# All taps of the long convolution in the mixer stage, three channel tiles by turns

**Profiler page.** How to read it: one execution, slowest core, us unless ns; L and a number is a source line. 1 busy time by engine, 2 the same in 40 slices (tenths; PEclk the granted TensorE clock), 3 DMA queues, 4 the chain that set the end, 5 groups by cost and what they waited for, 6 DMA issues and landing times.

```text
span 962.8 us, 13491 instructions
## 1 busy us (share of the span) xinstructions
PE 953.2 (99%) x4878; PEld 814.2 (85%) x4878; DVE 725.7 (75%) x841; ACT 423.5 (44%) x523; POOL 104.4 (11%) x128
## 2 busy tenths in 40 slices
PE   9999999999999999999999999999999999999997
PEld 7888888888888888888888888899889989989985
DVE  5458888889888898886585434589986886796698
ACT  5433333333333322224365332367735745754674
POOL 1100000001000001113200000131102111111111
PEclk9999999999999999999999999999999999999999
DMA  6323322232232222223235333558999679778964
GB/s 246 97 90 118 107 93 93 88 113 93 92 109 87 88 78 95 89 88 132 87 98 209 110 106 108 200 146 206 277 258 236 191 188 249 183 190 259 252 189 131
DMA packets 39483, 141.26 MB, mean 147 GB/s; under 512 B 4496, under 2 KB 4624, under 8 KB 39440
## 3 DMA queue, kind: packets, MB, share of 16 engines
q1 hardware_dynamic: 30912, 110.27, 32.8%
q0 software_dynamic: 7712, 27.27, 15.4%
q10 hardware_dynamic: 816, 3.15, 0.9%
HBM read 136.47 MB, written 4.19 MB: 146 GB/s over the span
## 4 chain that ended last, share of the span: by engine, by line
PE 97%; DVE 2%; issue 1%; ACT 0%; POOL 0%; DVEq 0%; POOLq 0%
PE ps L1543 26%; PE ps L1547 26%; PE ps L1545 26%; PE ps L1706 6%; PE ps L1708 6%; PE ps L1710 6%; PE ps L1617 1%; PE ps L1647 1%; PE ps L1586 1%; DVE w_lo L1026 1%; DVE end L1382 0%; DVE wide L1377 0%; DVE wide L1394 0%; PE ps L1645 0%; DVE wide L1375 0%
## 5 line engine op out<-in xcount | busy, mean ns | idle before, releaser
L1543 PE MATMUL ps<-a_hi,w_hi 128*128 128x512 f32 x576 | 225.7, 392 | 0.0
L1545 PE MATMUL ps<-a_lo,w_hi 128*128 128x512 f32 x576 | 224.2, 389 | 0.0
L1547 PE MATMUL ps<-a_hi,w_lo 128*128 128x512 f32 x576 | 224.1, 389 | 0.0
L1026 DVE TENSOR_TENSOR w_lo<-raw,w_hi 128x1024 fp32r<-128x1024 f32 x124 | 153.2, 1238 | 91.5 <-ACT w_hi L662 91.1
L662 ACT ACTIVATE w_hi<-raw 128x1024 fp32r<-128x1024 f32 x124 | 130.2, 1056 | 192.3 <-PE ps L1547 119.3
L1102 DVE SCALAR_TENSOR_TENSOR conf<-glu,cols,conf (+1 forms) x240 | 186.9, 779 | 27.5 <-DVE conf L1102 26.4
L1543 PEld LDWEIGHTS ps<-a_hi,w_hi 128*128 128x128 f32 x576 | 108.2, 188 | 22.6 <-issue 0.5
L1547 PEld LDWEIGHTS ps<-a_hi,w_lo 128*128 128x128 f32 x576 | 108.1, 188 | 22.7
L1545 PEld LDWEIGHTS ps<-a_lo,w_hi 128*128 128x128 f32 x576 | 108.2, 188 | 22.5 <-issue 0.5
L1026 DVE TENSOR_TENSOR w_lo<-glu,w_hi 128x1024 fp32r<-128x1024 f32 x56 | 67.6, 1222 | 34.9 <-ACT w_hi L662 34.7
L1543 PE MATMUL ps<-w_hi,h_hi 128*128 128x512 f32 x224 | 87.9, 392 | 0.2
(11 more groups left out here) (171 smaller groups left out, 1611.0 us busy)
## 6 DMA issues: line engine op xcount, KB each, us to landing
raw<-units_in SPq DMA_DIRECT2D x142, 512.0 KB, 3.3
glu<-units_in SPq DMA_DIRECT2D x26, 512.0 KB, 6.9
glu<-units_in POOLq DMA_DIRECT2D x26, 512.0 KB, 8.3
raw_d<-units_in POOLq DMA_DIRECT2D x24, 512.0 KB, 6.7
raw_v<-units_in SPq DMA_DIRECT2D x16, 512.0 KB, 6.3
raw_d<-units_in SPq DMA_DIRECT2D x8, 512.0 KB, 6.3
conf<-x_in SPq DMA_DIRECT2D x4, 512.0 KB, 4.6
conf<-x_in ACTq DMA_DIRECT2D x1, 2048.0 KB, 7.8
```

Of the source, the lines that this page charges most:

```text
L1026: return nc.vector.tensor_tensor(dst, src, hi, ALU.subtract)
L1543: nc.tensor.matmul(ps[:, bank, :], left_hi, right_hi, start=first, stop=False, skip_group_check=on_top)
L1545: nc.tensor.matmul(ps[:, bank, :], left_hi, right_lo, start=False, stop=False, skip_group_check=on_top)
L1547: return nc.tensor.matmul(ps[:, bank, :], left_lo, right_hi, start=False, stop=final, skip_group_check=on_top)
```

**Timings so far.**

| | before |
|---|---|
| median of 3 runs | 965.51 us (963.89 to 967.35) |
| span of the profiled execution | 962.8 us |
| TensorE busy | 953.2 us, 99% |
| VectorE busy | 725.7 us, 75% |
| ScalarE busy | 423.5 us, 44% |
| GpSimd busy | 104.4 us, 11% |
| taps of the long convolution (L1102) | 240, busy 186.9 us, idle before them 27.5 us |
| share of the chain of waits that ended last | PE 97%, DVE 2% |

**Task.**

```python
def causal_dwconv(x, w):
    k, c = w.shape
    return lax.conv_general_dilated(
        x, w[:, None, :].astype(x.dtype), window_strides=(1,), padding=[(k - 1, 0)],
        dimension_numbers=("NWC", "WIO", "NWC"), feature_group_count=c)

y_a = a_b * causal_dwconv(a_c * a_h, conv_a_w)                       # 3 taps
y_c = causal_dwconv(c_a * jax.nn.sigmoid(c_g), conf_dw_w) + conf_dw_b   # 31 taps
y_c = jax.nn.silu(layer_norm(y_c, conf_ln_g, conf_ln_b))
merged = (jax.nn.sigmoid(g_a) * (y_a @ w_branch[0])
          + jax.nn.sigmoid(g_c) * (y_c @ w_branch[1])
          + jax.nn.sigmoid(g_s) * (y_s @ w_branch[2]))
```

**Change tried.** Taps are laid out by a table of steps. Each step of a tile's period names, in order, taps of the tile itself (`OWN`), of the tile before it (`NEXT`) and of the tile before that (`LATE`). A tile still has 30 taps on VectorE: 15 `OWN`, 9 `NEXT`, 6 `LATE`, so that from tile 2 on a period holds 30 of them where it held 21. Each tap waits for the previous tap of its own tile. The gate stage keeps only those that are left over for tiles 6 and 7, in its first two pairs. GpSimd's sums wait for the counts that answer to this order.

```diff
-TAPS_OWN = (4, 4, 3, 4)
-TAPS_NEXT = (3, 3)
-N_OWN, N_NEXT = sum(TAPS_OWN), sum(TAPS_NEXT)
-N_LATE = CONF_K - 1 - N_OWN - N_NEXT
+OWN, NEXT, LATE = "own", "next", "late"
+TAP_STEPS = ((LATE, NEXT, LATE, NEXT, LATE), (LATE, NEXT, LATE, NEXT, LATE),
+             (OWN, NEXT, OWN, NEXT, OWN, OWN), (OWN, OWN, NEXT, OWN, OWN), (OWN, NEXT, OWN, OWN),
+             (OWN, NEXT, OWN, OWN, OWN))
+BEHIND = {OWN: 0, NEXT: 1, LATE: 2}
...
+LAST_TAPS = ((NEXT, LATE, NEXT, LATE, NEXT, LATE, NEXT), (LATE, NEXT, LATE, NEXT, LATE, NEXT, NEXT, NEXT))
...
-                pool.wait_ge(conf_tap, KT * (N_OWN + N_NEXT) + N_LATE * (j + 1))
+                pool.wait_ge(conf_tap, taps_done(j))
...
+            def conf_one(tile, k, before):
+
+                if before is not None:
+                    dve.wait_ge(conf_tap, before)
+                nc.vector.scalar_tensor_tensor(
+                    out=conf[:, tile, :], in0=glu[:, tile, k:k + SEQ],
+                    scalar=cols[:, tile, COL_CONF + k:COL_CONF + k + 1], in1=conf[:, tile, :],
+                    op0=ALU.mult, op1=ALU.add).then_inc(conf_tap, 1)
...
+                def taps(step):
+                    for kind in TAP_STEPS[step]:
+                        if kind not in kinds:
+                            continue
...
+                        conf_one(j.times(1, -BEHIND[kind]), FIRST_TAP[kind] + n, before)
 
                 after(u)
                 split_lo(u.plus(RING))
-                taps_next(0)
+                taps(0)
...
                 split_lo(u.plus(1 + RING))
-                taps_next(1)
+                taps(1)
...
-                taps_own(0)
+                taps(2)
...
-                taps_own(1)
+                taps(3)
...
-                taps_own(2)
+                taps(4)
...
-                taps_own(3)
+                taps(5)
...
-            with dve.Fori(0, KT // 2) as i:
+            for b in range(2):
+                u = Count(U_GATE + 2 * b)
+                after(u)
+                split_lo(u.plus(RING))
+                if b == 0:
+                    last_taps(0)
+                else:
+                    very_last_taps(0, N_LATE // 2)
+                add_branch(u, Count(b), Count(b), b, first=True)
+                split_lo(u.plus(1 + RING))
+                if b == 0:
+                    last_taps(1)
+                else:
+                    very_last_taps(N_LATE // 2, N_LATE - N_LATE // 2)
+            with dve.Fori(0, KT // 2 - 1) as i:
                 for b in range(2):
-                    u = Count(U_GATE + 2 * b, i, 4)
-                    j = Count(b, i, 2)
+                    u = Count(U_GATE + 4 + 2 * b, i, 4)
+                    j = Count(2 + b, i, 2)
                     after(u)
                     split_lo(u.plus(RING))
-                    here = N_LATE // 2
-                    base = KT * (N_OWN + N_NEXT)
-                    conf_taps(j.times(1), 1 + N_OWN + N_NEXT, here,
-                              lambda n: j.times(N_LATE, base + n))
                     add_branch(u, j, j, b, first=True)
                     split_lo(u.plus(1 + RING))
-                    conf_taps(j.times(1), 1 + N_OWN + N_NEXT + here, N_LATE - here,
-                              lambda n: j.times(N_LATE, base + here + n))
```

More of the change, by code:

```diff
@@ L191, with taps_before, taps_done @@
 LAST_PRODUCT = {(1, 0): 2, (1, 1): 6, (0, 1): 7, (0, 0): 4}
-TAPS_OWN = (4, 4, 3, 4)
-TAPS_NEXT = (3, 3)
-N_OWN, N_NEXT = sum(TAPS_OWN), sum(TAPS_NEXT)
-N_LATE = CONF_K - 1 - N_OWN - N_NEXT
+OWN, NEXT, LATE = "own", "next", "late"
[3 more added lines that the diff above has]
+BEHIND = {OWN: 0, NEXT: 1, LATE: 2}
+ORDER_OF_TAPS = tuple(kind for step in TAP_STEPS for kind in step)
+N_OWN, N_NEXT, N_LATE = (ORDER_OF_TAPS.count(kind) for kind in (OWN, NEXT, LATE))
+FIRST_TAP = {OWN: 1, NEXT: 1 + N_OWN, LATE: 1 + N_OWN + N_NEXT}
+assert N_OWN + N_NEXT + N_LATE == CONF_K - 1
+PER_PERIOD = CONF_K - 1
+SHORT = 2 * PER_PERIOD - (2 * N_OWN + N_NEXT)
+LAST_TAPS = ((NEXT, LATE, NEXT, LATE, NEXT, LATE, NEXT), (LATE, NEXT, LATE, NEXT, LATE, NEXT, NEXT, NEXT))
+def taps_before(j):
+    return PER_PERIOD * j - SHORT if j >= 2 else N_OWN * j
+def taps_done(j):
+    if j + 2 < KT:
+        last = max(n for n, kind in enumerate(ORDER_OF_TAPS) if kind == LATE)
+        return taps_before(j + 2) + last + 1
+    return taps_before(KT) + N_NEXT + N_LATE * (j - KT + 3)
 BLOCKS = ((0, 0), (1, 0), (2, 0), (0, 1), (1, 1), (2, 1), (3, 0), (3, 1))
@@ L1094, in _ @@
             dve.wait_ge(pads_ready, 2)
[L1096 to L1105, removed]
@@ L1107, in mix_tile @@
-            def mix_tile(u, j, b, first):
-                tile = j.times(1)
[L1110 to L1127, removed]
+            def conf_one(tile, k, before):
[5 more added lines that the diff above has]
+                    op0=ALU.mult, op1=ALU.add).then_inc(conf_tap, 1)
@@ new lines, in mix_tile, with place_of, so_far @@
+            def mix_tile(u, j, b):
+                tile = j.times(1)
+                made = {OWN: 0, NEXT: 0, LATE: 0}
+                kinds = [kind for kind in (OWN, NEXT, LATE) if BEHIND[kind] <= j.first]
+                period = [kind for kind in ORDER_OF_TAPS if kind in kinds]
+                def place_of(kind, n):
+                    return [at for at, other in enumerate(period) if other == kind][n] + 1
+                def so_far(n):
+                    return j.times(PER_PERIOD, n - SHORT) if j.first >= 2 else N_OWN * j.first + n
+                def taps(step):
+                    for kind in TAP_STEPS[step]:
+                        if kind not in kinds:
+                            continue
+                        n = made[kind]
+                        made[kind] += 1
+                        if n:
+                            before = so_far(place_of(kind, n - 1))
+                        elif kind == OWN:
+                            before = None
+                        else:
+                            after_it = 0 if kind == NEXT else ORDER_OF_TAPS[::-1].index(NEXT)
+                            before = so_far(-after_it)
+                        conf_one(j.times(1, -BEHIND[kind]), FIRST_TAP[kind] + n, before)
@@ L1186, in _, with last_taps, very_last_taps @@
             for b in range(2):
-                mix_tile(Count(U_MIX + PER_TILE * b), Count(b), b, first=b == 0)
+                mix_tile(Count(U_MIX + PER_TILE * b), Count(b), b)
             with dve.Fori(0, KT // 2 - 1) as i:
                 for b in range(2):
[L1190 to L1193, removed]
+                    mix_tile(Count(U_MIX + PER_TILE * (2 + b), i, 2 * PER_TILE), Count(2 + b, i, 2), b)
+            def last_taps(step):
+                behind = sum(LAST_TAPS[:step], ())
+                at = taps_before(KT) + len(behind)
+                made = {kind: behind.count(kind) for kind in (NEXT, LATE)}
+                base = taps_before(KT)
+                order = sum(LAST_TAPS, ())
+                for kind in LAST_TAPS[step]:
+                    n = made[kind]
+                    made[kind] += 1
+                    if n:
+                        before = base + [m for m, other in enumerate(order) if other == kind][n - 1] + 1
+                    else:
+                        before = base - (0 if kind == NEXT else ORDER_OF_TAPS[::-1].index(NEXT))
+                    conf_one(KT - 1 if kind == NEXT else KT - 2, FIRST_TAP[kind] + n, before)
+            def very_last_taps(first, many):
+                for n in range(first, first + many):
+                    conf_one(KT - 1, FIRST_TAP[LATE] + n, taps_before(KT) + N_NEXT + N_LATE + n)
             def add_branch(u, n, j, b, first=False):
```

**Outcome.** Slower: a run takes 0.58% more time than it did.

The changed kernel takes 970.91 us (median of 5 runs, 968.92 to 972.23) against 965.51 us. The ratio is 1.0058 with a 95% interval of 1.0046 to 1.0070: 5.4 us slower. The profiled execution spans 970.3 us.

A forecast was written before the change was run, and what follows sets the result against it. TensorE was taken to set the pace, with VectorE overtaking it at 35.3 against 33.8 us per tile; a 10.8 us lag against 4.7 us slack stalls TensorE about 6 us: 971.3 us against 965.5, range 965.5 to 976.5.

The forecast's parts named there:

- 4.7 us of slack: Second gate product: needs all of b_lo, which before the change is complete at 329.6 us and needed at 334.3.
- TensorE sets the pace and doesn't wait in the mixer: Mixer: TensorE's spatial products recur every 33.78 us without waiting; the gate stage losing its taps brings nothing back.
- The price of a tap: VectorE: a tap waiting for the one just before starts 0.93 us after it; something independent can start after 0.67 us.
- The period: VectorE's time per mixer tile after the change: 35.3 us against TensorE's 33.8, with 30 taps taking 21.7 us.
- The lag at the last low part: VectorE at tile 7's b_lo: about 9 us built up, plus 1.6 us for four more taps: 10.8 us.
- The growth: Mixer: VectorE falls behind 1.5 us per tile over six steps, after tiles 0 and 1 still fit, to about 9 us.
- TensorE stands for about 6 us: Second gate product: TensorE waits about 6 us for b_lo, the 10.8 us lag exceeding 4.7 us of slack.
- The ring of four weight units hides the lag: Weight units for TensorE: the ring, three units of 5.6 us, hides VectorE's 10.8 us lag.

**Why the prediction was right.**

**The main cause.** VectorE's period of one mixer tile, 35.05 us, is longer than TensorE's 33.78 us. The low part of branch A's last tile is therefore started 8.2 us later, against 4.7 us of slack, and TensorE stands for 3.4 us in front of the second product of the gate stage. From 1.1 us after that pause it ran for some 3 us at about half rate, 1.8 us more for that product. By the traces the product starts 3.6 us later for the pause and takes 1.8 us longer, and the two make up the measured difference of 970.91 and 965.51 us, 5.4 us. Two runs isolate it: with all taps kept but nine of them put behind that last low part, and the taps that follow it thinned out over the gate stage, the kernel took 965.53 us; with three taps per tile left out, 965.59 us.

**TensorE sets the pace and doesn't wait in the mixer; so the change has nothing to win.** Right. Where the stall was removed, the time was that of before, not less, although VectorE was far less busy in the gate stage.

**The price of a tap: 0.93 us behind its own predecessor, 0.67 us otherwise.** Right for the tiles that run in a loop, from tile 2 on, and these hold all the periods of 30 taps. Five interleaved taps took 3.31 us, 0.66 us each, and the six that still follow their own predecessor kept the 0.18 us gap. It is no price of the dependence alone: in the two written-out tiles chained taps followed each other at 0.75 us. The period was forecast as 35.3 us (its own terms add up to 35.4) and measured at 35.05.

**The lag at the last low part: forecast 10.8 us, measured 8.2.** The mechanism was right, the size too high, in two terms. The growth was counted for six periods at 1.5 us; it was 1.25 us, in five: from tile 1 to tile 2 the lag behind the kernel before stayed at 2.0 us, as that kernel slipped by 0.9 us there itself, and only then went 3.3, 4.5 and on to 8.2 at tile 7. The reader's check is that start to start of the same instruction, tile by tile, shows both the slope and the tile where it begins.

**TensorE stands for about 6 us.** This step missed. It stood for 3.4 us: 8.2 us of lag less 4.7 us of slack, where 10.8 less 4.7 was forecast. That the forecast came so close, 971.3 us for 970.9 measured, is luck in part. A term that the prediction did not have, the clock, put back 1.8 of the missing 2.6 us, and the forecast itself adds only 5.8 us to 965.5 where its terms give 6.1. Some 1 us after the pause the matmuls came 0.43 us apart in place of 0.23 for 3 us, and the granted clock was 0.50 over 339 to 342 us, 1.2 in place of 2.4 GHz. With 15 unused matmuls put into the pause the product behind it started at the same instant and took 5.58 us and not 7.21, and the kernel took 968.38 us. The Trainium skill, in "TensorE: Matmul & The Clock Gate", Part 1, says that the array's clock is gated by how busy the engine has lately been and knows only half and full rate. The trace agrees: 0.43 us is close to twice the 0.23 us of the matmuls around it.

**The ring of four weight units hides the lag.** Right for the changed kernel: TensorE waited for no low part of a weight in the mixer or the gate stage. With the nine taps put directly behind the last low part and nothing thinned out, the stall there was gone, TensorE waited for low parts of weights instead, 0.62 and 0.95 us, and the kernel took 968.11 us. So a second limit stood behind the first. But by the sizes, and no run parts the two, the lag alone would not have reached it without what GpSimd added (next paragraph).

**Not forecast, and harmless here: GpSimd.** Its channel sums started at 341.08 us, right behind VectorE's step on the last tile that they waited for, and not at 352 us as before; so they ran while VectorE was still busy with taps. VectorE's weight splits then took 2.31 us for 1.22, its taps 1.52 for 0.75. With the taps thinned out this was still so, and the time was that of before. It costs TensorE time only where VectorE has no room: in the run with the nine taps directly behind the last low part, 14 taps took 15.4 us where 14 x 0.67 makes 9.4, and those 6 us are more than the 1.6 us that TensorE then waited for weights. The Trainium skill, in "GPSIMD Engine Reference", section 1, Specifications, puts such contention down to SBUF interfaces that GpSimd shares with VectorE, for VectorE instructions with two SBUF inputs. The trace agrees as far as it goes: all the slowed ones (taps, splits, `c_lo`) read two tensors from SBUF, and each slowed down while GpSimd worked.

**What to carry to other kernels.**

When work moves to the helper engine of a stage, compare the two engines' periods, not their busy shares: 1.3 us too much per tile was invisible for five tiles and was paid at the first wait that needs all of them. Interleaving independent chains did what it can, 0.66 in place of 0.93 us per step in the loop (against 0.75 in written-out code it would save a third of that), but the engine that sets the pace wasn't waiting for the chain, so it bought room and no time. If a stage must end late, put what the next stage reads first ahead of what it doesn't read, and thin the rest out; moving it just behind what the first reader needs handed the lag, here with GpSimd's slowing on top, to the next wait.

**What the runs showed of the hardware.**

A pause of 3.41 us in TensorE was followed by about 1.1 us, four matmuls, at the full rate and only then by a slow stretch of about 3 us; pauses of 0.62 and 0.95 us were followed by none. A tap on VectorE over 128x512 float32 started 0.93 us after its predecessor when it waited for it in a loop, 0.75 us after it in written-out code, and 0.66 us after an independent one. The same step took twice as long, 1.52 us for 0.75, beside a GpSimd addition of two 128x512 float32 tiles.
